# Expert matmuls with an address that advances by one addition, and the second layer's experts copied to bfloat16 ahead of their use

**Profiler page.** How to read it: one execution, slowest core, us unless ns; L and a number is a source line. 1 busy time by engine, 2 the same in 40 slices (tenths; PEclk the granted TensorE clock), 3 DMA queues, 4 the chain that set the end, 5 groups by cost and what they waited for, 6 DMA issues and landing times. The chain is left out here.

```text
span 2835.8 us, 40997 instructions; the slowest of 8 cores (2766.8 to 2835.8 us)
## 1 busy us (share of the span) xinstructions
PE 1888.5 (67%) x11104; PEld 942.4 (33%) x11104; DVE 859.0 (30%) x1534; ACT 834.1 (29%) x1357; POOL 529.3 (19%) x475
## 2 busy tenths in 40 slices
PE   3679899886287567679445667878853777677920
PEld 2335555543132222223134543444421222222300
DVE  1113433345511111111136751322335111111148
ACT  2323444441011111112133334554530112111223
POOL 2020001010111111112255410111011111111147
PEclk9778999997578778789767877887765989888965
DMA  9873333236186879972574434011122879986368
GB/s 180 152 127 82 97 97 90 68 74 154 30 164 148 162 155 189 190 168 90 146 217 147 134 75 107 23 68 38 46 72 49 178 156 192 195 176 140 87 217 294
DMA packets 90545, 366.82 MB, mean 129 GB/s; under 512 B 21744, under 2 KB 23536, under 8 KB 84336
## 3 DMA queue, kind: packets, MB, share of 16 engines
q0 software_dynamic: 45712, 213.09, 40.6%
q1 hardware_dynamic: 44640, 151.10, 14.8%
HBM read 835.94 MB, written 94.96 MB: 328 GB/s over the span
## 5 line engine op out<-in xcount | busy, mean ns | idle before, releaser
L1100 PE MATMUL ps<-pc_wall,pcv_hTv 128*128 x1568 | 533.3, 431 | 293.2 <-DMA pc_wall<-wexp,pc_lidx 250.1
L1100 PEld LDWEIGHTS ps<-pc_wall,pcv_hTv 128*128 128x128 bf16 x1568 | 161.6, 104 | 626.3 <-issue 612.4
L1067 POOL DMA_INDIRECT pc_ring<-h2d,pc_gid x98 | 93.4, 953 | 977.3 <-PE ps L1100 875.3
L1100 PE MATMUL ps<-pc_wall,pcv_AT 128*128 x784 | 249.4, 381 | 8.5 <-DVE pcv_AT L1215 3.0
L1182 ACT ACTIVATE pcv_sg<-ps 128x512 bf16<-128x512 f32 x98 | 58.5, 597 | 638.4 <-PE ps L1100 638.4
L1176 ACT ACTIVATE pcv_hTv<-ps 128x1024 bf16<-128x1024 bf16 x98 | 100.3, 1023 | 360.8 <-PE ps L1110 360.8
L1215 DVE COPY pcv_AT<-ps 128x512 bf16<-128x512 bf16 x98 | 41.6, 424 | 526.8 <-PE ps L1137 499.3
L1800 ACT ACTIVATE pe_PT<-ps 128x512 bf16<-128x512 f32 x312 | 163.7, 603 | 125.9 <-PE ps L1694 125.2
L481 PE MATMUL ps<-pb_hTg,pb_win 128*128 128x256 bf16 x1152 | 143.3, 290 | 16.5 <-DMA pb_win<-a_w_in 9.9
L484 PE MATMUL ps<-pb_win,pb_hTg 128*128 128x512 bf16 x576 | 137.4, 402 | 13.6 <-DMA pb_win<-a_w_in 13.6
L515 PE MATMUL ps<-pb_wout,pb_prodT 128*128 128x512 bf16 x576 | 138.8, 403 | 9.7 <-DVE pb_tmp L696 9.7
(11 more groups left out here) (247 smaller groups left out, 2524.2 us busy)
## 6 DMA issues: line engine op xcount, KB each, us to landing
yd<-pcu_ysb SPq DMA_DIRECT2D x98, 512.0 KB
pb_wa<-ada_w POOLq DMA_DIRECT2D x40, 512.0 KB, 5.9
xd<-pb_xr SPq DMA_DIRECT2D x18, 512.0 KB, 2.6
pd_xb<-xd SPq DMA_DIRECT2D x18, 512.0 KB, 3.9
pb_xin<-x SPq DMA_DIRECT2D x16, 512.0 KB, 5.0
pb_win<-a_w_in POOLq DMA_DIRECT2D x8, 1024.0 KB, 62.3
pb_xr<-x SPq DMA_DIRECT2D x16, 512.0 KB, 5.8
xd<-pd_xb SPq DMA_DIRECT2D x16, 512.0 KB
```

Source lines behind the costliest of these rows:

```text
L1067: E.rows_in[v % RING].landed(e.indirect_dma_start(out=ring[:, v % RING, :], out_offset=None, in_=C.h2d, in_offset=bass.IndirectOffsetOnAxi ...
L1100: m = e.matmul(out, lhsT, wall[:, bass.ds(at, 512)], start=start, stop=stop)
```

**Starting point.**

- median of 3 runs: 2828.83 us (2818.35 to 2833.52)
- the profiled execution: 2837.34 us; span of its slowest core (core 2) 2835.8
- spans of the 8 cores: 2766.8 to 2835.8 us
- mean granted TensorE clock of the cores: 0.798 to 0.813
- PE busy: 1888.5 us, 67%
- DVE, ACT, POOL busy: 859.0, 834.1, 529.3 us
- software queue (POOL): 213.09 MB, 40.6% of the 16 DMA engines' span
- hardware queue (SP): 151.10 MB, 14.8%

**Computes.**

```python
g1..g2, shifts, scales = split(silu(c) @ ada_w[i] + ada_b[i], 6)
x = x + g1 * mixer_i(modulate(rmsnorm(x, norm1_g[i]), sh1, sc1))
h = modulate(rmsnorm(x, norm2_g[i]), sh2, sc2)
for e in range(16):
    y = (silu(h @ w_gate[e]) * (h @ w_up[e])) @ w_down[e]   # 1024 -> 512 -> 1024
    out = out + gates[..., e:e + 1] * y
x = x + g2 * out
```

**Change tried.** Three things are changed.

1. The register of a visit holds the byte address of its slot (`slotoff` is now computed as column x 2 + base). It is advanced by one addition ahead of each matmul but the first of gate, and the matmul instruction is built by hand with that register as the address of its moving operand.
2. Layer 1's experts 1 to 15 are copied by DMA from float32 to bfloat16 into a new DRAM tensor `wbf`. Six go in the stream: 16 copies of 48 rows, one behind each even piece from 16 to 46. Nine go in attention, one ahead of the wait of each of the blocks 0 to 8.
3. Layer 1 gathers its experts from `wbf` (the row index is lowered by the kept expert's 128 rows), and POOL waits for all copies before its first gather. Layer 0 keeps loading float32.

```diff
+    C.wbf = nc.dram_tensor("wbf", [(NE - KEPT) * 128, EW], BF16, kind="Internal").ap()
...
             for p in range(8, 48):
                 piece(p)
+                if p >= 16 and p % 2 == 0:
+                    cast_rows(C, e, (p - 16) // 2 * CAST_ROWS, CAST_ROWS)
...
+EARLY_CAST = 6
+CAST_ROWS = EARLY_CAST * 128 // 16
...
+    tab[:, 397] = p - KEPT * 128
...
-    step(e.tensor_scalar(out=Q.slotoff[:, 0:nv], in0=Q.slot[0:1, 0:nv], scalar1=float(EW), scalar2=None, op0=ALU.mult), "slotoff")
+    step(e.tensor_scalar(out=Q.slotoff[:, 0:nv], in0=Q.slot[0:1, 0:nv], scalar1=float(EW * 2), scalar2=float(WALL_OFF), op0=ALU.mult, op1=ALU.add), "slotoff")
...
-    wexp = I.wexp[layer]
+    wexp = C.wbf if layer == 1 else I.wexp[layer]
...
+            if layer == 1:
+                e.wait_ge(E.w_cast.sem, E.w_cast.at((NE - KEPT) * 128))
             e.wait_ge(E.loads.sem, E.loads.at(layer))
...
-            def weights_mm(out, lhsT, v, col, start, stop):
-
-                at = off[v] + col
-                m = e.matmul(out, lhsT, wall[:, bass.ds(at, 512)], start=start, stop=stop)
-                for x in ([at] if col else []) + [at * 2, at * 2 + WALL_OFF]:
-                    nc.free_register(cache.lookup(x).val)
-                return m
+            def weights_at(v):
+
+                reg[v] = e.alloc_register("slot%d_%d" % (layer, v))
+                e.reg_load(reg[v], Q.slotoff[0:1, v:v + 1])
+
+            def weights_mm(out, lhsT, v, step, start, stop):
+
+                if step:
+                    e.reg_add(reg[v], reg[v], step)
+                rhs = mybir.RegisterAccessPattern(ap=[((S + KEPT) * EW, 128), (1, 512)], dtype=BF16, memsetref=wall.name + "_set", regref=reg[v].name,
+                                                  is_regloc_offset=False, reg_ap_offset=reg[v].name, const_ap_offset=0, const_sub_tensor_id=0)
+                return e.add_instruction(mybir.InstMatmult(
+                    name=nc.get_next_instruction_name(), engine=mybir.EngineType.PE, ins=[rhs, e.lower_ap(lhsT, for_matmul_weights=True)], outs=[e.lower_ap(out)],
+                    start_tensor_calc=start, stop_tensor_calc=stop, tile_size=(128, 128), tile_position=(0, 0)))
...
-                    m = weights_mm(C.ps[2 * (v % 2)][:, :], hTv[v % 2][:, k * 128:(k + 1) * 128], v, k * DE, k == 0, k == 7)
+                    m = weights_mm(C.ps[2 * (v % 2)][:, :], hTv[v % 2][:, k * 128:(k + 1) * 128], v, 1024 if k else 0, k == 0, k == 7)
...
+def cast_rows(C, e, r, n):
+
+    C.M.w_cast.landed(e.dma_start(out=C.wbf[r:r + n, :], in_=C.I.wexp[1][KEPT * 128 + r:KEPT * 128 + r + n, :], max_dma_last_dim=8192), r + n)
...
             for i in range(16):
+                if KEPT + EARLY_CAST + i < NE:
+                    cast_rows(C, e, EARLY_CAST * 128 + i * 128, 128)
                 e.wait_ge(x_in[i % 6].sem, x_in[i % 6].at(i))
```

More of the change, by code:

```diff
@@ L912, in route @@
     step(e.tensor_tensor(out=w2, in0=w2, in1=run, op=ALU.add), "slot")
-    step(e.tensor_scalar(out=Q.slotoff[:, 0:nv], in0=Q.slot[0:1, 0:nv], scalar1=float(EW), scalar2=None, op0=ALU.mult), "slotoff")
+    step(e.tensor_scalar(out=Q.slotoff[:, 0:nv], in0=Q.slot[0:1, 0:nv], scalar1=float(EW * 2), scalar2=float(WALL_OFF), op0=ALU.mult, op1=ALU.add), "slotoff")
     step(e.tensor_tensor(out=bst, in0=bst, in1=q2, op=ALU.mult), "l0")
     step(e.tensor_tensor(out=q2, in0=q2, in1=bst, op=ALU.subtract), "l1")
-    step(e.tensor_scalar(out=w, in0=w, scalar1=128.0, scalar2=C.ctab[:, 345:346], op0=ALU.mult, op1=ALU.add), "l2")
+    step(e.tensor_scalar(out=w, in0=w, scalar1=128.0, scalar2=C.ctab[:, 397:398] if layer == 1 else C.ctab[:, 345:346], op0=ALU.mult, op1=ALU.add), "l2")
     step(e.scalar_tensor_tensor(out=w, in0=w, scalar=-float(NO_ROW), in1=q2, op0=ALU.add, op1=ALU.mult), "l3")
@@ L950, in slot_cols @@
     return wall[:, s * EW:(s + 1) * EW]
[L953 to L957, removed]
 class MoeEvents:
@@ L971, in __init__ @@
         self.w_kept = Ev(nc, "c_w_kept", K)
+        self.w_cast = Ev(nc, "c_w_cast", K)
         self.w_in = [Ev(nc, "c_w_in%d" % i, K) for i in range(S)]
@@ L1047, in _ @@
         def _(e):
-            if layer == 0:
-                C.w_rows = e.to_reg(NE * 128 - 1)
+            w_rows = e.to_reg(((NE - KEPT) if layer == 1 else NE) * 128 - 1)
             E.tab_in.landed(e.dma_start(out=C.cbf[:], in_=I.cbf), (layer, 1))
@@ L1055, in load @@
                     in_offset=bass.IndirectOffsetOnAxis(ap=Q.lidx[:, v:v + 1], axis=0),
-                    bounds_check=C.w_rows, oob_is_err=False), (layer, v))
+                    bounds_check=w_rows, oob_is_err=False), (layer, v))
+            if layer == 1:
+                e.wait_ge(E.w_cast.sem, E.w_cast.at((NE - KEPT) * 128))
             e.wait_ge(E.loads.sem, E.loads.at(layer))
@@ L1092, in _ @@
             E.table_mm.up(m, layer)
-            reg, off = {}, {}
-            cache = e.get_value_cache()
-            def weights_mm(out, lhsT, v, col, start, stop):
-                at = off[v] + col
-                m = e.matmul(out, lhsT, wall[:, bass.ds(at, 512)], start=start, stop=stop)
-                for x in ([at] if col else []) + [at * 2, at * 2 + WALL_OFF]:
-                    nc.free_register(cache.lookup(x).val)
-                return m
+            reg = {}
+            def weights_at(v):
[9 more added lines that the diff above has]
+                    start_tensor_calc=start, stop_tensor_calc=stop, tile_size=(128, 128), tile_position=(0, 0)))
             def row_transposes(v):
@@ L1113, in gate @@
             def gate(v):
-                reg[v], off[v] = number(e, "slot%d_%d" % (layer, v), Q.slotoff[0:1, v:v + 1], (S + KEPT - 1) * EW)
+                weights_at(v)
                 if v == 0:
@@ L1128, in up @@
                 for k in range(8):
-                    m = weights_mm(C.ps[2 * (v % 2) + 1][:, :], hTv[v % 2][:, k * 128:(k + 1) * 128], v, (8 + k) * DE, k == 0, k == 7)
+                    m = weights_mm(C.ps[2 * (v % 2) + 1][:, :], hTv[v % 2][:, k * 128:(k + 1) * 128], v, 1024, k == 0, k == 7)
                 E.up_mm.up(m, (layer, v))
@@ L1146, in down @@
                     for f in range(4):
-                        m = weights_mm(C.ps[6 + half][:, :], AT[v % 2][:, f * 128:(f + 1) * 128], v, 16 * DE + f * D + half * 512, f == 0, f == 3)
+                        m = weights_mm(C.ps[6 + half][:, :], AT[v % 2][:, f * 128:(f + 1) * 128], v, 2048 if f else 1024 - half * 6144, f == 0, f == 3)
                     E.down_mm.up(m, (layer, v, half))
```

**Predicted.** Bound by TensorE's register-delayed expert matmuls and by waits for expert loads; 57 (layer 0) + 186 (layer 1) - 8 (stream) - 3 (attention) = 232 us gained, 2837.3 to 2605 profiled, median 2597; own range 2545 to 2665, wide range 2540 to 2735.

**Outcome.** Faster: a run takes 5.6% less time than it did.

| | before | after |
|---|---|---|
| median of the runs | 2831.18 us (2818.35 to 2846.16, 4 runs) | 2702.37 us (2670.91 to 2739.58, 4 runs) |
| ratio, 95% interval | | 0.9444 (0.9362 to 0.9527) |
| profiled execution | 2837.34 us, span 2835.8 on core 2 | 2677.86 us, span 2676.3 on core 6 |
| spans of the 8 cores | 2766.8 to 2835.8 us | 2565.0 to 2676.3 us |
| PE busy on that core | 1888.5 us, 67% | 1668.4 us, 62% |

The kernel is faster by 4.7 to 6.4%, 157 us by the ratio. In two of the four runs one die had a lower TensorE clock, which the median holds and the ratio leaves out. Timed again beside two of the experiments, the changed kernel took 2674.69 us, a ratio of 0.9446 (0.9386 to 0.9506).

What follows compares the result with a forecast made beforehand.

Steps and rivals of the forecast that it cites:

- Spacing 0.216: Expert matmuls of both layers: with one register addition each they start 0.216 us apart instead of 0.306, the array setting the pace.
- A visit 6.4: One expert visit on TensorE: 24 x 0.216 + 0.70 + 0.5 us, so 6.4 us, 2.75 less than 9.14.
- The rest: Part of a visit beside its matmuls and transposes: between 0 and 1.1 us, taken as 0.5.
- Layer 1, 186: Second expert layer: a gain of 186 us, from 139 in gaps, 19 in the first six visits and 28 at the end.
- Layer 0, 57: First expert layer, still float32: a gain of 57 us, from 19 in three-visit gaps, 7 at the start, 31 at the end.
- Copies in the stream, 8: Stream of ada_w pieces: copies lengthen the crowded stretch from 150 to 200 us, a loss of 8 us (0 to 22).
- Copies in attention, 3 (0 to 15): Attention: nine copies of 20 us, one a block, lose 3 us (0 to 15), the start being the weak place.
- It begins when both have landed: Start of attention: the first copy, behind the kept expert on its queue, begins once nrow and that expert have landed.
- The clock gives it back: Rival on TensorE: denser packing is granted 0.8 of the clock, a matmul takes 0.27 us, result 2665 us; chance 0.09.
- bfloat16 loads no faster: Rival in layer 1: bfloat16 expert loads are no faster, so the layer gains 51 us, result 2732 us; chance 0.08.
- Slow copies, from 61 us an expert: Rival in stream and attention: copies at 61 us an expert cost the whole gain, beyond that the kernel is slower; chance 0.05.
- The larger stall at the start of the stream or of attention: Rival at the stream's or attention's start: a larger stall there, 20 to 50 us more; chance 0.03.

**Why the prediction was right and where it was wrong.**

By its own steps, on core 2, for which its sum was made: 57 + 186 - 8 - 3 = 232 forecast, 170 measured. The wide range holds because it takes in rivals up to 2735; the sum alone, with its own range up to 2665, was too hopeful.

- **Spacing 0.216: right.** So was the reason, three instructions at 0.08 (0.096 measured) against an array that needs 0.216.
- **A visit 6.4: 5.85.** The rest, taken as 0.5, is gone: 24 x 0.216 + 0.70 is already 5.88.
- **Layer 1, 186: right in size (177).** It took 352.9 in median, near the 345 forecast. Its parts were off both ways on core 2: the first six visits gained 20 (19 forecast), the gaps 121 (139), the rest 35 (28). Loads cost 10.3 instead of 9.5 and the waits 51.2 in median, not under 50. The queue's share was 212 us against 180, of which two more loads on core 6 are 21.
- **Layer 0, 57: 47 on core 2 and 30 in median over the cores.** The mechanism is there (waits up from 118.2 to 207.6 in median). The term came from the core with the longest layer 0, and other cores, which gain less there, now set the end: core 6 gained 25 in layer 0 and ended last.
- **Copies in the stream, 8: 11 on core 2, 15 in median.** The place (150 to 200) was right, and within its bounds. A copy of 48 rows is 10.8 us of all engines, not 7.5, and lands in 13.4 us on core 2 and 15.4 on core 6, where 14 was the bound.
- **Copies in attention, 3 (0 to 15): 42. This is the step that failed**, and two thirds of the miss. The price of a copy was taken from a load that counts its reads: 20 us instead of 28.8. Nine are 259 us of all engines, which still fits under attention. What was missed is who else uses the engines: the argument asked whether POOL waits and whether the ninth copy ends in time, and both held. It did not ask how long the small loads and stores of SP's queue take while the engines are full, nor that VectorE waits for h2d's buffer (18.2 us in three such waits stood in the trace of before already). "It begins when both have landed" was no protection either: nrow landed in 51.0 us instead of 47.2 on core 2, and in 54.7 instead of 44.6 on core 6.
- **The clock gives it back: refuted.** 1.00 was granted from 2500 to 2552 with TensorE busy 50.37 of 52 us. The Trainium skill's 13/16 for a die with three cores in dense matmuls (TensorE: Matmul & The Clock Gate, Part 1: The HAM clock gate) does not show in this row. Cores 4, 6 and 7 share a die; from 2500 to 2530, each counted from the start of its own span, all three were in their tails, at a granted 1.00 and with matmuls 0.216 us apart (the rows of cores 4, 6 and 7):

```profile
2500.00:2530.00 30.00, 30.00 (x191) 15.70 (x190) 9.14 (x16) 10.66 (x15) 9.75 (x10) 1.00 0.47 134
2500.00:2530.00 30.00, 29.84 (x182) 15.39 (x184) 9.04 (x15) 10.55 (x15) 9.75 (x10) 1.00 0.61 201
2500.00:2530.00 30.00, 30.00 (x182) 15.23 (x180) 9.27 (x16) 10.66 (x15) 5.85 (x6) 1.00 0.48 124
```

- **bfloat16 loads no faster: refuted** by 10.3 us against 20. **Slow copies, from 61 us an expert: refuted** at 28.8. **The larger stall at the start of the stream or of attention, 20 to 50 us more, given 0.03, is what happened**, though all through attention's copies and not only at its start.

With the sum corrected by what was measured, 170 on core 2 and 10 for the change of the slowest core, the profiled 2837.3 becomes 2677, the 2677.86 of the profiled execution. This is bookkeeping and proves nothing; it shows that no stage is left out.

**What to carry to other kernels.**

When a transfer is put under a stage as "hidden", price it by read and written bytes together, and then list every small load and store of that stage with who waits for its landing: they pay, not the engine that issues. Put such copies where the DMA row is low and no buffer turns over, and in small shares; here that alone took the same change from 0.9446 to 0.9257 (two chips, each beside the kernel before). Price a term on the median core as well as on the slowest, since the end passes to another core.

**What the runs showed of the hardware that was not expected.**

- A cast copy from DRAM to DRAM moved 327 GB/s of read and written bytes, 109 GB/s of written ones: 28.8 us for 3.15 MB in bfloat16.
- With the engines full, a store of 256 KB landed in 25.0 us instead of 4.0, though on another queue.
- Descriptors of 1024 elements let small transfers through sooner (54.7 to 46.7 us for nrow) but held the issuing engine for up to 66.6 us at one issue.
- A register addition on TensorE's sequencer costs 0.096 us, whatever register it is on, and two of them just hide behind a matmul of 512 columns.
